# Order of operations around the two layer norms, the HGRN levels, the state update and the output projections in a two-layer decoder step

### What is the reference?

```python
for l in range(DEPTH):                       # DEPTH = 2
    mixed, st_new = token_mixer(x, *st, *mix_w)
    x = layer_norm(ALPHA * x + mixed, ln1_g[l], ln1_b[l])
    if l % 2 == 0:
        ff = swiglu(x, w_ff_gate[j], w_ff_up[j], w_ff_down[j])
    else:
        ff = moe_swiglu(x, w_router[j], b_router[j], w_ex_gate[j], w_ex_up[j], w_ex_down[j])
    x = layer_norm(ALPHA * x + ff, ln2_g[l], ln2_b[l])

def layer_norm(x, g, b):
    xc = x - mean(x)
    return xc * rsqrt(mean(xc * xc) + EPS) * g + b
```

### What was edited?

Nine things, none of which changes what is computed.

- Norms: DVE multiplies by the gain together with the reciprocal root; ACT adds the shift and rounds in one operation where it had two; the shift of the unrounded tile is added later, during the dense part.
- The first two output chunks behind a norm (of gate and up; of the projection f) are made together, all products with the rounded tokens first, those with the rests of the tokens after them. In layer 0 the projection f starts before the rest of its weights is there.
- The rounding of the second dense unit moves from before the squares of norm 1 to behind them.
- The mean takes the last tile in a second matmul, so that DVE need not add it to the sum first; the residual's two tokens' parts are added up ahead of the projection's result.
- PE multiplies the matrix of ones by the identity, without use of the result, in places where it waits (`spin`): at the start and around each norm.
- The exponentials of level 1 are taken three fillers earlier; the update of the first HGRN state pair ahead of the first convolution step.
- The roots of the HGRN norm come ahead of a weight rounding; two rests of the mLSTM output come one product earlier, and the projection that uses them waits for each apart.

The diff, cut to its core:

```diff
@@ -605,10 +605,60 @@
+            def first_hidden():
+                pe.wait_ge(ff_ul, 2)
+                wh, wl = [[w.rearrange("p (k n) -> p k n", k=KC)[:, :, chunk(0)] for w in both] for both in (ff_high[0:2], ff_rest[0:2])]
+                outs = [bank[g][:, 0:T] for g in range(2)]
+                for k in range(KC):
+                    pe.wait_ge(*ac_s.at("x high 1", 0, k))
+                    for g in range(2):
+                        nc.tensor.matmul(outs[g], wh[g][:, k], x1h[:, k, :], start=k == 0, stop=False)
+                        nc.tensor.matmul(outs[g], wl[g][:, k], x1h[:, k, :], start=False, stop=False)
+                for k in range(KC):
+                    pe.wait_ge(ff_x, k + 1)
+                    for g in range(2):
+                        mm = nc.tensor.matmul(outs[g], wh[g][:, k], x1l[:, k, :], start=False, stop=k == KC - 1)
+                        if k == KC - 1:
+                            mm.then_inc((ff_gate, ff_up)[g], 1)
+            def first_projections(l):
+                wh, wl = [[w.rearrange("p (k n) -> p k n", k=KC)[:, :, chunk(m)] for m in range(2)]
+                          for w in split_at_home(l, "f", 0, 0)]
+                outs = [claim(pe, "G", l, "f", 0, m)[:, 0:T] for m in range(2)]
+                if l == 0:
+                    pe.wait_ge(*ac_s.at("unit high", 0, "f", 0, 0))
+                    pe.wait_ge(*ac_s.at("xin high", 2, 1))
+                else:
+                    pe.wait_ge(*dv_s.at("unit rest", l, "f", 0, 0))
+                for k in range(KC):
+                    if l > 0:
+                        pe.wait_ge(*ac_s.at("x high 2", l - 1, k))
+                    for m in range(2):
+                        nc.tensor.matmul(outs[m], wh[m][:, k], xh[:, k, :], start=k == 0, stop=False)
+                        if l > 0:
+                            nc.tensor.matmul(outs[m], wl[m][:, k], xh[:, k, :], start=False, stop=False)
+                if l == 0:
+                    pe.wait_ge(*dv_s.at("unit rest", 0, "f", 0, 0))
+                    for k in range(KC):
+                        for m in range(2):
+                            nc.tensor.matmul(outs[m], wl[m][:, k], xh[:, k, :], start=False, stop=False)
+                for k in range(KC):
+                    pe.wait_ge(*dv_s.at("x rest", l, k))
+                    for m in range(2):
+                        mm = nc.tensor.matmul(outs[m], wh[m][:, k], xl[:, k, :], start=False, stop=k == KC - 1)
+                        if k == KC - 1:
+                            mm.then_inc(*pe_s.done("mm", l, "f", 0, m))
+                table[("pe", "unit", l, "f", 0, 0)] = pe_s.count
             def dense():
+                first_hidden()
                 for m in range(FC):
                     for g, signal in enumerate((ff_gate, ff_up)):
+                        if m == 0:
+                            continue
                         u = m // 2 * 2 + g
@@ -618,8 +668,6 @@
                         for k in range(KC):
-                            if m == 0 and g == 0:
-                                pe.wait_ge(ff_x, k + 1)
                             mm = turned_product(out, wh[:, k], wl[:, k], x1h[:, k, :], x1l[:, k, :], k == 0, k == KC - 1)
@@ -648,7 +696,7 @@
                     if ready is not None and i == 0 and m == 0:
-                        pe.wait_ge(*dv_s.at(ready, l, k))
+                        pe.wait_ge(*dv_s.at(ready, l, k // 2 if ready == "hB rest" else k))
                     mm = turned_product(out, wh[:, k], wl[:, k], sh[:, k, :], sl[:, k, :], k == 0, k == KC - 1)
@@ -972,15 +1020,33 @@
                 out = claim(pe, "M", l, name)
+                spin(out, 5)
                 for k in range(KC):
...
-            def width_mean(l, name):
-
-                nc.tensor.matmul(claim(pe, "M", l, name)[:, 0:T], ones, xsum, start=True, stop=True)\
-                    .then_inc(*pe_s.done(name, l))
+            def spin(out, n):
+                for _ in range(n):
+                    nc.tensor.matmul(out[:, 0:P], ones, ident, start=True, stop=True)
+            def spin_to_normed(l, which):
+                out = of(l, "mu" + which)
+                spin(out, 4)
+                pe.wait_ge(*ac_s.at("free", l, "var" + which))
+                spin(out, 9)
+                pe.wait_ge(*dv_s.at("nrm" + which, l, 0))
+                spin(out, 3)
+            def width_mean(l, name, summed, last):
+                out = claim(pe, "M", l, name)[:, 0:T]
+                pe.wait_ge(*summed)
+                nc.tensor.matmul(out, ones, xsum, start=True, stop=False)
+                pe.wait_ge(*last)
+                nc.tensor.matmul(out, ones, x1T[:, KC - 1, :], start=False, stop=True).then_inc(*pe_s.done(name, l))
@@ -1122,12 +1188,15 @@
             for t, (t0, r) in enumerate(TT):
-                pe.wait_ge(load[("x", "x1", "x2")[t]], 16)
                 for i in range(2):
                     out = claim(pe, "M", 0, "xin", t, i)
+                    if i == 0:
+                        spin(out, 8 if t == 0 else 3)
+                        pe.wait_ge(load[("x", "x1", "x2")[t]], 16)
                     for c in range(4):
...
                     mm.then_inc(*pe_s.done("xin", t, i))
+            spin(claim(pe, "M", 0, "xin", len(TT)), 12)
             def parameters():
@@ -1143,9 +1212,10 @@
+                first_projections(l)
                 for name in ("f", "q"):
-                    for m in range(4):
-                        project(l, name, 0, m, xh, xl, "x rest" if name == "f" else None)
+                    for m in range(2 if name == "f" else 0, 4):
+                        project(l, name, 0, m, xh, xl)
                         if name == "q" and m == 0:
@@ -1217,20 +1287,18 @@
                         head_spread(l)
-                for h in range(HB):
-                    pe.wait_ge(*dv_s.at("hB rest", l, h))
-                for name, sh, sl, ready in (("pb", hBh, hBl, None), ("wo", mgh, mgl, "merged rest")):
+                for name, sh, sl, ready in (("pb", hBh, hBl, "hB rest"), ("wo", mgh, mgl, "merged rest")):
                     for i in range(2):
...
                             project(l, name, i, m, sh, sl, ready)
-                pe.wait_ge(*dv_s.at("sum1", l))
-                width_mean(l, "mu1")
+                width_mean(l, "mu1", dv_s.at("sum1", l), dv_s.at("res1", l, KC - 1))
                 width_sums(l, "var1", sqL, ac_s, "sq1")
+                spin_to_normed(l, "1")
                 if l % 2 == 0:
                     dense()
-                    pe.wait_ge(ff_sum, KC - 1)
-                    width_mean(l, "mu2")
+                    width_mean(l, "mu2", (ff_sum, KC - 2), (ff_res, KC))
                     width_sums(l, "var2", sqL, ac_s, "sq2")
+                    spin_to_normed(l, "2")
                 else:
@@ -1348,19 +1416,20 @@
                     nc.scalar.activation(sqL[:, k, :], src[:, k, :], ACT.Square).then_inc(*ac_s.done("sq" + which, l, k))
+                if l == 0 and which == "1":
+                    dense_high(1)
                 act.wait_ge(*pe_s.at("var" + which, l))
...
                     act.wait_ge(*dv_s.at("nrm" + which, l, k))
-                    nc.scalar.activation(dst[:, k, :], src[:, k, :], ACT.Identity,
-                                         scale=par[:, k, PAR["g" + which] + l:PAR["g" + which] + l + 1],
-                                         bias=par[:, k, PAR["b" + which] + l:PAR["b" + which] + l + 1])\
-                        .then_inc(*ac_s.done("ln" + which, l, k))
+                    shift_ = par[:, k, PAR["b" + which] + l:PAR["b" + which] + l + 1]
                     if l == 0:
-                        act.wait_ge(*ac_s.last())
-                        nc.scalar.activation((x1h if which == "1" else xh)[:, k, :], dst[:, k, :], ACT.Copy)\
+                        nc.scalar.activation((x1h if which == "1" else xh)[:, k, :], src[:, k, :], ACT.Identity, bias=shift_)\
                             .then_inc(*ac_s.done("x high " + which, l, k))
+                    else:
+                        nc.scalar.activation(dst[:, k, :], src[:, k, :], ACT.Identity, bias=shift_)\
+                            .then_inc(*ac_s.done("ln" + which, l, k))
@@ -1375,12 +1444,20 @@
-            def dense():
+            def shifted(l, k):
+                act.wait_ge(ff_x, k + 1)
+                nc.scalar.activation(x1T[:, k, :], x1T[:, k, :], ACT.Identity, bias=par[:, k, PAR["b1"] + l:PAR["b1"] + l + 1])\
+                    .then_inc(*ac_s.done("ln1", l, k))
+            def dense(l):
...
                     dense_high(m + 2)
+                    if 2 <= m < 2 + KC:
+                        shifted(l, m - 2)
                     act.wait_ge(ff_gate, m + 1)
@@ -1520,9 +1597,10 @@
                     step()
+                    decays(l, hf, 1)
                     step()
                     for lv in range(-1, LEVELS):
-                        if 0 <= lv < LEVELS - 1:
+                        if 1 <= lv < LEVELS - 1:
```

(66 more changed lines are left out.)

### What did one profiled run look like?

The page is one execution under the profiler, slowest core; times in us unless marked ns, Lnnn a source line. Parts: engine busy times, 40 slices in busy tenths (PEclk is TensorE's granted clock), DMA queues, the critical chain, the costliest instruction groups (busy, mean ns, idle before and its releaser), DMA issues.

```text
span 2267.4 us, 34022 instructions
## 1 busy us (share of the span) xinstructions
PE 2127.9 (94%) x14450; PEld 1856.1 (82%) x14450; DVE 1561.0 (69%) x1796; ACT 1144.6 (50%) x1139; POOL 107.3 (5%) x177
## 2 busy tenths in 40 slices
PE   7889999999899978989999998999999999999995
PEld 7778768889899977877678897788888888888884
DVE  5655846866544446567458574879898898979796
ACT  6453334333433336543332332667676676767673
POOL 1001021000000010011120000000000000000000
PEclk9999999999899989999999998999999999999998
DMA  6233525845244423335428643899898998989992
GB/s 179 91 101 108 172 94 185 286 149 168 75 150 149 131 92 102 116 90 173 124 81 272 223 137 130 289 326 366 320 360 325 332 356 311 366 319 361 316 366 78
DMA packets 290518, 474.44 MB, mean 209 GB/s; under 512 B 17963, under 2 KB 160571, under 8 KB 290361
## 3 DMA queue, kind: packets, MB, share of 16 engines
q1 hardware_dynamic: 280668, 445.45, 57.8%
q0 software_dynamic: 9600, 26.75, 3.5%
q10 hardware_dynamic: 92, 0.00, 0.0%
HBM read 440.14 MB, written 29.92 MB: 207 GB/s over the span
## 4 chain that ended last, share of the span: by engine, by line
PE 81%; DVE 8%; ACT 5%; DMA 4%; issue 2%; SPq 0%; DVEq 0%; ACTq 0%
PE bank L598 12%; PE bank L600 12%; PE bank L599 12%; PE bank L604 10%; PE bank L606 10%; PE bank L605 10%; PE bank L1006 2%; ACT mixer_high L1261 2%; DMA weights<-in_w_in 2%; PE bank L843 1%; PE bank L977 1%; PE bank L1055 1%; DMA out_hgrn_sample<-weights 1%; DVE arena L1850 1%; PE bank L870 1%
## 5 line engine op out<-in xcount | busy, mean ns | idle before, releaser
L1973 DVE TENSOR_TENSOR unit_rest<-weights,unit_high 128x2048 fp32r<-128x2048 f32 x198 | 452.2, 2289 | 85.2 <-ACT unit_high L1395 84.3
L1395 ACT ACTIVATE unit_high<-weights 128x2048 fp32r<-128x2048 f32 x198 | 380.5, 1925 | 154.8 <-PE bank L600 154.8
L1783 DVE TENSOR_TENSOR mixer_rest<-weights,mixer_high 128x2048 fp32r<-128x2048 f32 x90 | 205.6, 2288 | 144.2 <-ACT mixer_high L1261 144.1
L604 PE MATMUL bank<-tokens_in_high,mixer_high 128*128 128x320 f32 x896 | 285.4, 319 | 14.6 <-DVE tokens_in_rest L2491 6.8
L598 PE MATMUL bank<-unit_high,tokens_high 128*128 128x512 f32 (+1 forms) x768 | 290.8, 379 | 2.0 <-DVE tokens_rest L1979 2.0
L600 PE MATMUL bank<-unit_high,tokens_rest 128*128 128x512 f32 (+1 forms) x768 | 286.4, 373 | 0.0
L599 PE MATMUL bank<-unit_rest,tokens_high 128*128 128x512 f32 (+1 forms) x768 | 286.1, 373 | 0.0
L606 PE MATMUL bank<-tokens_in_high,mixer_rest 128*128 128x320 f32 x896 | 279.5, 312 | 0.0
L605 PE MATMUL bank<-tokens_in_rest,mixer_high 128*128 128x320 f32 x896 | 279.4, 312 | 0.0
L1261 ACT ACTIVATE mixer_high<-weights 128x2048 fp32r<-128x2048 f32 x90 | 171.5, 1908 | 130.8 <-PE bank L606 56.4
L604 PEld LDWEIGHTS bank<-tokens_in_high,mixer_high 128*128 128x128 f32 x896 | 170.7, 191 | 22.9 <-DVE tokens_in_rest L2491 7.6
(11 more groups left out here) (437 smaller groups left out, 4101.3 us busy)
## 6 DMA issues: line engine op xcount, KB each, us to landing
weights<-in_w_in SPq DMA_DIRECT2D x72, 1024.0 KB, 5.8
weights<-in_w_ex_gate SPq DMA_DIRECT2D x67, 1024.0 KB, 6.6
weights<-in_w_ex_up SPq DMA_DIRECT2D x66, 1024.0 KB, 6.4
weights<-in_w_ex_down SPq DMA_DIRECT2D x65, 1024.0 KB, 6.8
arena<-in_w_ex_down SPq DMA_DIRECT2D x23, 1024.0 KB, 6.9
arena<-in_w_ex_up SPq DMA_DIRECT2D x22, 1024.0 KB, 6.5
arena<-in_w_ex_gate SPq DMA_DIRECT2D x21, 1024.0 KB, 6.6
weights<-in_w_ff_gate SPq DMA_DIRECT2D x11, 1024.0 KB, 5.3
```

The costliest lines, as they stand in the source:

```text
L604: nc.tensor.matmul(out, wh, xh, start=start, stop=False)
L1395: nc.scalar.activation(high[n % MOE_SPLIT], raw[n % MOE_RAW], ACT.Copy).then_inc(mo_high, 1)
L1783: nc.vector.tensor_tensor(wl, unit_at(l, *u)[0], wh, ALU.subtract).then_inc(*dv_s.done("unit rest", l, *u))
L1973: nc.vector.tensor_tensor(rest[n % MOE_SPLIT], raw[n % MOE_RAW], high[n % MOE_SPLIT], ALU.subtract)\
```

### How fast was the old version?

| | |
|---|---|
| time, median of 3 runs | 2277.36 us (2277.05 to 2282.12) |
| the profiled execution: time / span | 2269.59 us / 2267.4 us |
| PE busy | 2127.9 us (94%) |
| DVE busy | 1561.0 us (69%) |
| ACT busy | 1144.6 us (50%) |
| chain that ended last | PE 81%; DVE 8%; ACT 5%; DMA 4%; issue 2% |

### Faster or slower?

The edit saved 1.6% of the run time.

| | before | after |
|---|---|---|
| time, median of 4 runs | 2277.26 us (2277.05 to 2282.12) | 2241.14 us (2237.12 to 2241.80) |
| ratio | | 0.9842 (95% interval 0.9822 to 0.9863) |
| the profiled execution: time / span | 2269.59 / 2267.4 us | 2241.80 / 2239.7 us |
| PE busy | 2127.9 us (94%) | 2140.0 us (96%) |
| DVE busy | 1561.0 us (69%) | 1559.7 us (70%) |

The change took 36 us off the median.

A forecast was written before the change was run, and what follows sets the result against it. PE was taken to bound the kernel, busy 94% of the span. The terms 11 + 8 + 6 + 5 + 3 + 9 + 1 summed to 43 us, taken as 40 us: 2237 us, with 2222 to 2254 us holding it 8 times in 10.

The forecast's parts named there:

- the smaller parts: State loads, mLSTM rests, roots and the kernel's start: shorter waits of PE, 10 us together.
- the discount of 3 us: Whole kernel: part of the summed 43 us comes back as waits for weights, so 40 us is taken.
- four waits of level 1: HGRN scan, each half of each layer: earlier exponentials remove most of PE's wait, part inherited by level 2; 11 us.
- The norms, forecast at 8, 6 and 5 us: Layer 0's first and second norm, layer 1's first: earlier squares, held clock, fewer ACT operations, rounded tokens first; 8, 6, 5 us.
- the mean's shorter tail: At each of three norms: the shorter tail of the mean gives 1 us, 3 us together.
- 9 us for the other waits: PE's waits for state loads (4.8 us), mLSTM rests (4.7) and roots (4.0): 9 of 13.5 us won.
- 1 us for the start: Kernel start: spins give perhaps 1 us, since they may outlast the wait they fill.
- The strongest other way: Norms and scan: half clock despite spins, exponentials delay copies freeing PE's banks; near 2288 us; slower by over 0.3%: 0.03.

### Why was the prediction right, and where its terms were not?

The main cause: PE sets the pace of nearly all of the kernel, and the change shortened its waits and its half-clock stretches at two kinds of place. Around the layer norms this is worth 23 us (16 to 30): with both the norms' new order and the dummy products (`spin`: ones times identity, read by nobody, to keep PE's clock up) taken back, the kernel's ratio to the one before rose from 0.9842 (0.9822 to 0.9863) to 0.9944 (0.9923 to 0.9965). In the HGRN scan it is worth about 16 us (7 to 25): with level 1's exponentials put back, the ratio was 0.9912 (0.9879 to 0.9945). In the profiles the stretches concerned got 13.8 us longer in the one and 13.9 us in the other, less than the ratios say. The two together are 39 us by these ratios against the 36 us measured, and with the first state pair, the roots of the HGRN norm, the mLSTM rests and the start put back the ratio stayed at 0.9846.

The forecast of 2237 us was 4 us below the measured 2241.14 us. That it came so close is in part luck: 10 us that were forecast for the smaller parts did not come, and the discount of 3 us and a scan that gave more than its 11 us made up for them.

- **The scan, forecast at 11 us for four waits of level 1.** The mechanism was right, the size rather low (16 us by the ratios, 13.9 us in the profiles). PE's waits at the low levels fell from 24.5 to 12.5 us and its longest from 4.4 to 1.5 us; the exponentials had stood behind a weight rounding that itself waited 3.9 us for PE. Of the 12 us, 2.5 us came back as a longer wait at level 5 (7.0 to 9.5 us). The four halves still got 13.9 us shorter, and the granted clock also rose: in layer 1's second half it is 0.96 with the exponentials in the old place and 1.00 with them in the new.
- **The norms, forecast at 8, 6 and 5 us, and 1 us each for the mean's shorter tail.** The mechanism was right at the first two, and the third was sized too high. At the first norm 30.7 us from the last residual step to the first use of both chunks became 22.1 us, 8.6 us less where 9 were forecast. At the second, the sums lost 2.4 us and the rest of the norm 3.2 us more (6.2 us, less the 3.0 us of level 1 in the same stretch), 5.6 us for 7. The third was forecast at 6 us: squares to root lost 1.7 us, and nothing was left behind the root. The logits lost 2.1 us (10.03 to 7.96 us), but the products behind them, which had been at the high clock level (granted clock 1.00), were now at the low one (0.50), 2.26 us in place of 1.34 us for the next group and 1.54 us in place of 0.93 us for the one after it. Where this slow stretch falls is not the dummy products' doing alone: with them kept and level 1's exponentials put back, these groups took 1.34 and 0.93 us; with the norms' order and the dummy products both put back, 2.26 and 1.54 us. What sets it stays open. The mean's two parts were never taken back alone; in the profiles the time from the last residual step to the first centred tile fell by 1.0, 0.3 and 1.0 us, and at the second norm none of it reached the squares. All this is about 17 us in the profiles where 22 were forecast (8.6, 5.6, and 1.7 with the mean's 1.0), and the run with order and dummy products put back says 23 us, with the mean's parts not among them.
- **The parts of the norms do different things.** Without the dummy products the squares' sums of the first two norms went back from 4.57 us to 6.23 and 7.58 us, with the new order kept. With the old order back and the dummy products kept, the sums stayed at 4.57 us and the stretch from root to the next norm went back by 4.1 us. Neither does the other's work: by the ratios 12 and 9 us alone, 23 us together; in the profiles 3.8 and 8.3 us alone, 13.8 us together. Which of the two is worth more is not shown.
- **The step that failed: 9 us for the other waits, and 1 us for the start.** Putting these four parts back left the ratio where it was (0.9846 against 0.9842), and the profile 8.7 us shorter. The waits for the mLSTM rests did vanish (4.7 us) and those for the roots fell (4.0 to 0.4 us, with 1.0 us more at a neighbour). But those for the HGRN state loads rose from 4.8 to 8.4 us and for the mLSTM state loads from 6.0 to 9.1 us; 19.9 us of such waits before, 19.3 us after. The prediction booked 9 of 13.5 us of waits as won; the runs showed that other waits of the same row took their place. For the HGRN states it is shown that the early first pair makes the wait: with the first pair alone put back, PE's wait fell to 3.5 us and the last load was issued 2.9 us earlier. The last load comes behind the second pair, whose update then started 1.6 us earlier. That the longer waits for the mLSTM states come from PE arriving earlier at a row of stores and loads that did not get quicker is argued from the traces: with all four parts put back they were 5.3 us, with the first pair alone 7.9 us, but no run changed those transfers alone.
- **The discount of 3 us for gains that come back.** It stood for waits for weights. What came back lay in the mixer's tail, where layer 0 lost 6.3 us between the convolution and the mLSTM norm: 3.0 us of them are longer waits for the mLSTM state loads (2.3 to 5.3 us). The granted clock was lower there too (0.91 in place of 0.95 in the first 73 us, 0.98 in place of 1.00 behind them).
- **The strongest other way (a clock that stays at half, and exponentials that hold up the banks)** did not come about: granted clock at the second norm was 1.00, at the first 0.93 over 24 us, and ACT rounds the weight behind the early exponentials at 58.22 us, where it did so at 58.46 us with them in the old place.

### What carries over to other kernels?

In an engine's program order, look for short work on the critical path that stands behind a copy which itself waits for the bottleneck engine: here three fillers' difference in place was worth about 16 us (7 to 25). Behind a reduction over all data, add the shift and round in one operation, and start with every product that needs only the rounded half. Before an update of resident data is moved ahead so that a later load can start, ask which load the bottleneck waits for last: serving the first of two loads early made the second, decisive one later.

### What did the runs show of the hardware that was not expected?

The granted clock of PE did not fall when the engine went idle but some time behind it. With the dummy products taken out, PE idled 4.08 us before the first product behind the second norm, at a granted clock of 1.00. It started at full clock (products 0.15 us apart from 818.98 us), fell to half (0.27 us apart) from 820.2 to 823.6 us while it was fully busy, and then rose again. Two windows of that kernel, in the idle stretch and in the slow one, and two products of the slow one:

```profile
815.00:817.00 2.00, 0.00 (x0) 0.00 (x0) 1.51 (x1) 0.46 (x1) 0.00 (x0) 1.00 0.00 0
820.20:823.60 3.40, 3.40 (x15) 3.40 (x14) 3.40 (x8) 1.87 (x5) 1.47 (x2) 0.51 0.02 5
```

```profile
820.43 0.47 PE L641 MATMUL bank<-tokens_in_high,mixer_rest 128*128 128x320 f32 x1
820.70 0.47 PE L639 MATMUL bank<-tokens_in_high,mixer_high 128*128 128x320 f32 x1
```

So a slow stretch in dense work can be the price of a wait some microseconds earlier. Dummy products do not always prevent it: behind the first norm, with only 1.82 us of idle between them, the real products still ran at half clock until 573.1 us. Second, the time of this kernel before the change varied from 2265.6 to 2282.1 us over the runs on three occasions, a spread of 16 us, as much as the early exponentials are worth; even beside the kernel before, the smaller parts cannot be told apart by the time alone.
